# Residual transfers 3 of the seven-product output projection, issued ahead of the operand sums

**Profile.** How to read it: one execution, slowest core, us unless ns; L and a number is a source line. 1 busy time by engine, 2 the same in 40 slices (tenths; PEclk the granted TensorE clock), 3 DMA queues, 4 the chain that set the end, 5 groups by cost and what they waited for, 6 DMA issues and landing times.

```text
span 849.0 us, 13163 instructions
## 1 busy us (share of the span) xinstructions
PE 832.1 (98%) x4634; PEld 694.4 (82%) x4634; DVE 563.4 (66%) x1331; ACT 422.4 (50%) x1030; POOL 65.6 (8%) x103
## 2 busy tenths in 40 slices
PE   8999999999999999999999999998999999999997
PEld 7887888888788888888888898886888888888885
DVE  6787677766678678678667878777735654455543
ACT  7865445444455445445545675347634544234422
POOL 3100000000000000000000001142100000000001
PEclk9999999999999999999999999999999999999999
DMA  8321112112112112103122279996312022341112
GB/s 293 101 81 37 38 38 69 44 44 64 34 36 56 35 33 56 35 23 93 45 71 70 73 237 299 284 200 123 124 63 88 28 72 75 104 168 57 43 51 99
DMA packets 59129, 76.14 MB, mean 90 GB/s; under 512 B 6196, under 2 KB 35000, under 8 KB 59064
## 3 DMA queue, kind: packets, MB, share of 16 engines
q1 hardware_dynamic: 51928, 63.77, 23.6%
q0 software_dynamic: 4832, 7.34, 5.1%
q10 hardware_dynamic: 2304, 4.20, 1.5%
HBM read 59.56 MB, written 8.39 MB: 80 GB/s over the span
## 4 chain that ended last, share of the span: by engine, by line
PE 92%; DVE 3%; issue 1%; ACT 1%; DMA 1%; POOL 0%; SPq 0%; POOLq 0%; ACTq 0%; DVEq 0%
PE bank L1707 15%; PE bank L1709 14%; PE bank L1708 14%; PE banks2to L1707 9%; PE banks2to L1709 9%; PE banks2to L1708 9%; PE banks6to L1771 4%; PE banks2to L1958 4%; PE bank L1984 2%; PE banks2to L1894 1%; PE bank L1986 1%; PE banks6to L1918 1%; PE banks6to L1709 1%; PE banks6to L1707 1%; PE banks6to L1708 1%
## 5 line engine op out<-in xcount | busy, mean ns | idle before, releaser
L1709 PE MATMUL bank<-w_hi,actT_lo 128*128 128x512 f32 x428 | 167.4, 391 | 0.0
L1707 PE MATMUL bank<-w_hi,actT_hi 128*128 128x512 f32 x400 | 161.0, 403 | 0.2
L1708 PE MATMUL bank<-w_lo,actT_hi 128*128 128x512 f32 x400 | 155.8, 389 | 0.0
L1328 DVE SCALAR_TENSOR_TENSOR w_lo<-w_raw,vecs,w_hi 128x512 fp32r<-128x512 f32 x120 | 86.7, 750 | 43.9 <-ACT w_hi L1068 43.8
L1709 PEld LDWEIGHTS bank<-w_hi,actT_lo 128*128 128x128 f32 x428 | 80.3, 188 | 17.4
L1068 ACT ACTIVATE w_hi<-w_raw,vecs 128x512 fp32r<-128x512 f32 x120 | 82.4, 719 | 16.3 <-DMA w_raw<-in_w_ckv 6.7
L1707 PEld LDWEIGHTS bank<-w_hi,actT_hi 128*128 128x128 f32 x400 | 76.0, 190 | 16.1 <-DVE w_lo L1328 1.4
L1708 PEld LDWEIGHTS bank<-w_lo,actT_hi 128*128 128x128 f32 x400 | 75.3, 188 | 13.9
L1709 PE MATMUL banks2to<-w_hi,actT_lo 128*128 128x512 f32 x164 | 64.0, 390 | 0.0
L974 POOL TENSOR_TENSOR rs_o<-var_o,neg_half 128x1 f32<-128x1 f32 (+1 forms) x48 | 28.6, 596 | 404.8 <-DVE var_o L1620 268.6
L1242 ACT ACTIVATE prob<-banks2to,neg_maxs 128x128 f32<-128x128 f32 (+7 forms) x64 | 46.9, 741 | 13.5 <-DVE neg_maxs L1594 13.2
(11 more groups left out here) (349 smaller groups left out, 2024.5 us busy)
## 6 DMA issues: line engine op xcount, KB each, us to landing
w_raw<-in_w_in SPq DMA_DIRECT2D x56, 256.0 KB, 2.8
w_raw<-in_w_ckv SPq DMA_DIRECT2D x32, 256.0 KB, 3.4
w_raw<-in_w_cq SPq DMA_DIRECT2D x32, 256.0 KB, 3.2
w_raw<-in_w_co SPq DMA_DIRECT2D x32, 256.0 KB, 2.8
stage_in<-in_x SPq DMA_DIRECT2D x8, 512.0 KB, 4.5
tile_a<-mixed ACTq DMA_DIRECT2D x16, 256.0 KB, 3.4
x_res<-in_x SPq DMA_DIRECT2D x8, 512.0 KB, 7.3
out<-x_res SPq DMA_DIRECT2D x7, 512.0 KB, 2.6
```

The source lines that it names most:

```text
L1328: return dve.scalar_tensor_tensor(dst, src, scale, hi.bitcast(F32), ALU.mult, ALU.subtract)
L1707: pe.matmul(dst, l_hi, r_hi, start=start, stop=False)
L1708: pe.matmul(dst, l_hi, r_lo, start=False, stop=False)
L1709: return pe.matmul(dst, l_lo, r_hi, start=False, stop=stop)
```

**Starting point.**

| what | before |
|---|---|
| median of three runs | 848.68 us |
| the profiled execution's own time | 850.82 us |
| its span | 849.0 us |
| PE busy | 832.1 us (98%) |
| VectorE (DVE) busy | 563.4 us (66%) |
| ScalarE (ACT) busy | 422.4 us (50%) |
| GpSimd (POOL) busy | 65.6 us (8%) |
| chain that ended last, PE's share | 92% |
| transfers `x_res` <- `w_hi_rows`, `x_res` <- `w_lo_rows` | 5 and 5 of 512 KB |

**Reference program.**

```python
mixed = jnp.concatenate([o_gla.reshape(B, S, GLA_WIDTH),
                         o_diff.reshape(B, S, DIFF_WIDTH)], axis=-1)
x = x + mixed @ w_out[l]            # the stretch of the change, 1024x1024 by 1024x1024
hc = rmsnorm(x, norm_cross_w[l])
mem_n = rmsnorm(mem, norm_mem_w[l])
x = x + cross_attention(hc, mem_n, w_cq[l], w_ckv[l], w_co[l])
return rmsnorm(x, final_norm_w)
```

**Patch.** Both cadd 3 transfers move in the list: from behind the stages of product 3 to right behind their cadd 2, inside product 2, ahead of the s5 transfer of the same n. On GpSimd's queue the order was cadd 2 (n=0), s5 (0), cadd 2 (1), s5 (1), cadd 3 (0), cadd 3 (1); it becomes cadd 2 (0), cadd 3 (0), s5 (0), cadd 2 (1), cadd 3 (1), s5 (1). The s4 sums keep their places, and no wait is added or taken away.

```diff
@@ -224,13 +224,13 @@
             if p == 4:
                 plan.append(("xa", 6, t))
             if p in (0, 1, 2, 4) and second:
-                plan.append(("cadd", (0, 1, 2, None, 4)[p], t // 2))
+                plan.extend([("cadd", (0, 1, 2, None, 4)[p], t // 2), *([("cadd", 3, t // 2)] if p == 2 else [])])
             if p == 1:
                 plan.append(("wsum", "t4", (t + 2) % 4))
             elif p == 2:
                 plan.extend([("xw22", t), *([("asum", "s5", t // 2)] if second else [])])
             elif p == 3:
-                plan.append(("cadd", 3, t) if t < 2 else ("asum", "s4", t - 2))
+                plan.extend([("asum", "s4", t - 2)] if t > 1 else [])
             elif p == 4:
                 plan.append(("nsq", t))
```

**Outcome.** The edit hardly moved the run time (+0.35%).

With the change the kernel takes 852.39 us (median of five runs, 851.2 to 853.11) against 848.68 us before (five runs by now, 848.38 to 849.02): ratio 1.0035, 95% interval 1.0024 to 1.0046. The profiled execution took 852.39 us itself, its span 850.6 us.

What follows compares the result with a forecast made beforehand. It took TensorE as 98% busy, losing time late where the change acts, waiting for product 5's last weights. Sum: 848.7 + 3 (later last weight) + 0.5 (stop, low clock); predicted 852.2 us, range 848.8 to 856.5.

Steps and rivals of the forecast that it cites:

- ScalarE's 17.32 us wait: ScalarE's copy of product 4 sits 17.32 us until cadd 3 (0) lands at 578.38; the change removes that wait.
- turns the queue round: GpSimd's queue: no bytes removed, never empty from 556.32; s5 (1), now last, should land near 581 rather than 574.3.
- its spacing of 4 us: Queue before the change: transfers land some 4 us apart (578.38 less 574.31), so the sixth ended near 581, an estimate.
- VectorE's chain: From s5 (1) landing: sum, add, norms, copies, splits, some 9.1 us; product 5's last weight near 590.1, 3 us later.
- A stop of TensorE in product 4: cadd 2 (1) slips, VectorE's add of product 3 to some 573.5; TensorE stands, mostly inside the same 3 us.
- some more time at the low clock: TensorE, with its stand in product 4: perhaps some more time at the low clock; the sum adds 0.5 us.
- The other side: Transfers overlap better, s5 (1) lands near 576, chain ends some 2 us sooner: 846.7 us; faster by over 0.2% 0.13.

**Why the prediction was right.**

It forecast a slower kernel, 852.2 us, and 852.39 us was measured. The main cause is the one it named; how near the number came is in part luck (last but one point below). The change puts both transfers of partial sums for product 3 (cadd 3, 512 KB each) ahead of the last transfer of the activation sums (s5, second half), on one software queue that is busy throughout. That last transfer then lands at 580.1 us (issue at 563.28, 16.83 us to landing) instead of by 574.31, and VectorE stands for it right in front of its add of product 4. With that transfer alone made late the kernel took 852.11 us; with the change as it is but that wait moved two adds down VectorE's order it took 847.43 us.

Point by point:

- *ScalarE's 17.32 us wait for the first cadd 3 transfer goes away.* It did: the copy of product 4 started at 574.99 us, on the matmuls, not at 578.38. Nothing came of it, since ScalarE then stood 4.85 us for VectorE's add.
- *The change removes no bytes; it turns the queue round, and whichever transfer goes last lands near 581 us.* It did: the last one landed at 580.1 us with the change, and before it at 580.9 (the second cadd 3 transfer, issue at 564.66, 16.2 us to landing). The 581 does not follow from the rows that the prediction gave for it: its spacing of 4 us put behind its landing at 578.38 gives 582.4. The spacing there was smaller, 2.5 us (580.9 less 578.38), and the two slips cancel. Landing of the second s5 transfer, counted from the issue of the first of the six transfers, by its place in the queue: third of six 14.5 us (562.42 + 7.8, less 555.73), fourth as before the change 18.0 (563.17 + 11.1, less 556.32), fifth 21.0 (561.90 + 14.3, less 555.17), sixth with the change 24.4 (580.11 less 555.71). Each place costs 3 to 3.5 us here. The Trainium skill, "DMA: Bandwidth & Descriptors", section "SWDGE vs HWDGE vs iDMA", says that a transfer that accumulates can go through the software queue alone, and that one such queue is allocated. The landing times agree with a single queue; that no other queue can take these transfers no run here shows.
- *VectorE's chain from there to the last weight of product 5 takes 9.1 us, so that weight is ready near 590.1, 3 us later.* The chain took 8.5 us (588.67 less 580.14) and started 0.9 us sooner than forecast, of which 0.6 is that the whole stretch began earlier (first issue at 555.71 against 556.32). Counted from the issue of the first transfer, the weight is 2.2 us later than before in the first profile of before (32.96 against 30.78) and 2.6 us in a second one (30.32, from 586.92 less 556.60). So this term was put 0.4 to 0.8 us too high. With the second s5 transfer alone made late the weight came 33.41 us behind the first issue (589.43 less 556.02), 2.6 or 3.1 us later than before, about as forecast, and that kernel lost 3.1 us (852.11 against 849.02).
- *A stop of TensorE in product 4, mostly inside the same 3 us.* It came, 1.69 us at 573.98, for a weight split behind VectorE's add of product 3. That it costs nothing of its own was shown: with only the transfer ahead of that add made late, TensorE stopped there for 2.53 us and the kernel took 849.25 us, ratio 1.0004 (0.9994 to 1.0014).
- *Perhaps some more time at the low clock, 0.5 us.* How large this term is stays open. From its last weight to the first transpose TensorE takes 5.14 us with the change (593.81 less 588.67), with matmuls at the lower level (granted clock 0.74 from 590 to 595 us). Before it, the same piece takes 5.14 us too in one profile, with eight such matmuls (592.24 less 587.10), and 3.52 us in another with none (590.44 less 586.92). So these traces allow anything from 0 to 1.6 us. The mean granted clock of whole runs speaks for the low end: 0.9976 over the five runs with the change, 0.9978, 0.9979 and 0.9982 over 31, 13 and 10 runs of the kernel before in other launches. That is 0.0002 to 0.0006 of some 850 us, 0.2 to 0.5 us by an estimate, from values that are rounded to 0.001 each. With 2.2 to 2.6 us for the late weight, about 1 us of the 3.7 us between the medians is then in no term. The stretch from the first issue to the first transpose takes 38.10 us with the change, and 35.92 or 33.84 us before it; the medians' 3.7 us lie between the two differences, 2.2 and 4.3. The forecast came within 0.2 us of the median, closer than its terms can be checked, and that is luck.
- *The other side: the second s5 transfer lands near 576 us and the time is 846.7.* With one cadd 3 transfer moved instead of two it landed at 576.2, and the kernel took 848.26 us, ratio 0.9988 (0.9978 to 0.9997): faster, but by less than that. The early transfer of cadd 3 was worth having; that of the second one ahead of s5 made the loss.

**What to carry to other kernels.**

On a queue that is never empty a transfer moved ahead takes its time from those it passes, so ask which engine waits for each one passed, and what stands behind that wait in the engine's order: here a wait of 17.32 us was removed and one of 3.27 us that came later in time did the harm. Move a transfer past only those whose waiters have slack (one of two here gained 0.12%), or move the waiting instruction down its engine's order first (with that, both moves together gained 0.21%). And a new stop of the busiest engine is not a loss by itself: it may stand there instead of standing later for the same chain.

**What the runs showed of the hardware.**

Six 512 KB transfers were issued within 7.5 to 8.9 us on GpSimd's software queue, and one and the same transfer, the second s5, landed 14.5, 18.0, 21.0 or 24.4 us after the first issue as it stood third, fourth, fifth or last. In two other kernels where it stood last it landed after 24.5 us (562.82 + 17.0, less 555.36) and 24.9 us (564.29 + 16.6, less 556.02). The landings sort by place in the queue.

TensorE's granted clock after the same stops is not the same from one execution to the next. The kernel before stood 1.95 us until 587.10 in one profile and 1.94 us until 586.92 in another; behind it eight matmuls started 0.43 us apart (1.2 GHz) in the first and none in the second, where they kept 0.23 us (2.4 GHz). From there to the first transpose the two took 5.14 and 3.52 us. That is 1.6 us, most of what the two profiles differ by over the stretch (35.92 against 33.84 us; another 0.4 us is the shorter first stop). The Trainium skill, "TensorE: Matmul & The Clock Gate", section "Wait — 56ns, not 53.3ns?", gives 426.7 ns and 215.7 ns from start to start for back-to-back matmuls of 512 columns at the two levels: the first agrees with the rows, and the second is a little under the 0.23 us that they show. A difference of 2 us between two single profiles of this kernel therefore says nothing on a change; medians or the distances inside the stretch do.
